# Item 0's tokens found in a pass of two values, and the routing weights worked out after the scaling of its rows

**Trace summary.** The page is one execution under the profiler, slowest core; times in us unless marked ns, Lnnn a source line. Parts: engine busy times, 40 slices in busy tenths (PEclk is TensorE's granted clock), DMA queues, the critical chain, the costliest instruction groups (busy, mean ns, idle before and its releaser), DMA issues.

```text
span 1504.9 us, 26328 instructions
## 1 busy us (share of the span) xinstructions
PE 1373.3 (91%) x8012; PEld 687.1 (46%) x8013; DVE 505.6 (34%) x1482; ACT 243.4 (16%) x408; POOL 129.0 (9%) x141
## 2 busy tenths in 40 slices
PE   6999999999499999999999899899989989887786
PEld 5997666679333434444433333333333333322222
DVE  5734443333533322323242222323322333223222
ACT  5422565221200000001010000100000000000000
POOL 1000001000011000000000110101011110100001
PEclk9999999999699999999999999999999999998899
DMA  9341032235477669999999999999999999999995
GB/s 305 100 131 34 14 98 79 70 108 224 182 287 303 245 256 406 373 401 347 417 353 415 410 414 403 409 416 409 414 408 411 409 410 415 411 411 412 416 415 213
DMA packets 94048, 464.91 MB, mean 309 GB/s; under 512 B 8488, under 2 KB 32968, under 8 KB 44856
## 3 DMA queue, kind: packets, MB, share of 16 engines
q1 hardware_dynamic: 81440, 434.14, 71.5%
q0 software_dynamic: 11696, 29.65, 7.5%
q10 hardware_dynamic: 872, 0.57, 0.1%
HBM read 449.23 MB, written 15.09 MB: 309 GB/s over the span
## 4 chain that ended last, share of the span: by engine, by line
DMA 43%; PE 26%; issue 2%; DVE 1%; SPq 1%; DVEq 0%; POOL 0%; ACT 0%; POOLq 0%; ACTq 0%
DMA ring<-in_w_gate_up_dram 22%; DMA ring<-in_w_down_dram 20%; PE PJ L1499 15%; PE SBK L1499 8%; PE TT L1552 1%; PE TT L1632 1%; DVE work L1147 0%; SPq L406 0%; PE SBK L1483 0%; SPq L353 0%; DVE work L1176 0%; DVE work L1178 0%; DVE work L1136 0%; SPq L403 0%; PE TT L1472 0%
## 5 line engine op out<-in xcount | busy, mean ns | idle before, releaser
L1499 PE MATMUL PJ<-ring,work 128*64 128x512 f32 (+2 forms) x3264 | 625.5, 535 | 72.2 <-DMA ring<-in_w_gate_up_dram 54.0
L1499 PEld LDWEIGHTS PJ<-ring,work 128*64 128x64 f32 (+2 forms) x3264 | 206.0, 133 | 420.4 <-issue 334.6
L1499 PE MATMUL SBK<-ring,work 128*64 128x512 f32 (+2 forms) x1632 | 295.8, 520 | 1.9 <-DVE work L1185 1.9
L1499 PEld LDWEIGHTS SBK<-ring,work 128*64 128x64 f32 (+2 forms) x1632 | 105.7, 131 | 187.9 <-issue 173.4
L1147 DVE COPY work<-PJ 128x256 f32<-128x256 f32 (+1 forms) x66 | 29.5, 488 | 281.0 <-PE PJ L1499 280.8
L526 POOL DMA_INDIRECT out_dram<-work,plan_i x42 | 66.2, 1576 | 606.5 <-issue 344.4
L737 ACT ACTIVATE work<-PJ 128x256 f32<-128x256 f32 (+1 forms) x66 | 25.4, 436 | 425.8 <-PE PJ L1499 425.8
L755 ACT ACTIVATE work<-SBK,plan_w 128x512 f32<-128x512 f32 (+2 forms) x42 | 27.7, 680 | 353.2 <-PE SBK L1499 353.2
L511 POOL DMA_INDIRECT work<-h_rows,plan_i x44 | 44.1, 1002 | 381.5 <-issue 184.7
L1287 PE MATMUL PJ<-w_hi,hT_hi 128*128 128x256 f32 x256 | 73.2, 286 | 0.0
L1287 PE MATMUL PJ<-w_lo,hT_hi 128*128 128x256 f32 x256 | 73.0, 285 | 0.0
(11 more groups left out here) (239 smaller groups left out, 1260.0 us busy)
## 6 DMA issues: line engine op xcount, KB each, us to landing
ring<-in_w_gate_up_dram SPq DMA_DIRECT2D x256, 1024.0 KB, 7.7
ring<-in_w_down_dram SPq DMA_DIRECT2D x128, 1024.0 KB, 7.3
raw<-in_w_in_dram SPq DMA_DIRECT2D x18, 1024.0 KB, 8.5
raw<-in_w_out_dram SPq DMA_DIRECT2D x4, 1024.0 KB, 6.8
work<-in_x_dram SPq DMA_DIRECT2D x4, 512.0 KB, 5.4
raw<-in_w_branch_b_dram SPq DMA_DIRECT2D x2, 1024.0 KB, 5.7
work<-rel_rows POOLq DMA_DIRECT2D x8, 256.0 KB, 3.6
raw<-in_w_branch_a_dram SPq DMA_DIRECT2D x2, 1024.0 KB, 5.5
```

What stands on the lines that cost most here:

```text
L1499: ins = mm(dst[j * b:(j + 1) * b, off + col:off + col + n], lhs[:, off + c * P + j_in * b:off + c * P + (j_in + 1) * b], w[:, j * W + col: ...
```

**Old kernel.**

| what | value |
|---|---|
| time, median of 3 | 1510.17 us (1508.66 to 1511.01) |
| profiled execution: time, span | 1506.58 us, 1504.9 us |
| PE busy, share of the span | 1373.3 us, 91% |
| DMA, share and rate, 420 to 440 us | 0.94, 338 GB/s |
| the same, 470 to 600 us | 0.82, 313 GB/s |
| the same, 600 to 772 us | 0.98, 382 GB/s |
| the same, 772 to 1505 us | 1.00, 400 GB/s |
| granted PE clock, 398 to 412, 412 to 420, 420 to 440 us | 0.50, 0.72, 1.00 |
| PE busy in 412 to 420, 420 to 440, 440 to 470 us | 8.00, 19.89, 25.88 us |
| last h2 rows issued to DRAM, first gather of item 0, its second | 392.8, 402.08, 403.43 us |
| last sorting matmul, item 0's transposes, its first weight matmul | 408.71, 408.86, 411.52 us |

**Task.**

```python
def moe(h, router_w, router_b, w_gate_up, b_gate_up, w_down, b_down):
    logits = (h @ router_w + router_b).astype(jnp.float32)
    top_v, top_i = lax.top_k(logits, TOP_K)          # TOP_K = 4 of 32 experts
    probs = jax.nn.softmax(top_v, axis=-1)           # the routing weights
    ...
    def expert_block(args):                          # a block of up to 128 tokens of one expert
        xb, e = args
        gu = xb @ w_gate_up[e] + b_gate_up[e]        # 1024 x 2048
        return clamped_swiglu(gu) @ w_down[e] + b_down[e]   # 1024 x 1024
    y_slots = lax.map(expert_block, (x_slots, blk_expert)).reshape(n_slots, D)
    y_assign = y_slots[dest] * w_sorted[:, None].astype(h.dtype)
    return jnp.zeros((T, D), h.dtype).at[tok_sorted].add(y_assign)
```

**Modification.** The eight operations that make the routing weights move from before the places to behind the scaling of item 0's rows. Item 0's plan becomes two: a first pass finds only its token numbers (two of the five values), and the old pass, now issued on TensorE behind the first two slots of item 0's up projection, finds its weights. The turning of the weights on TensorE moves behind that, and item 1's plan moves behind the third slot. The small arrays of the sorting move to other addresses, because `hits` is still needed.

```diff
--- before.py
+++ after.py
@@ -166,15 +166,15 @@
         prob = rt[:, 1120:1120 + TOPK * T].rearrange("p (t k) -> p t k", t=T)
         psum_t = rt[:, 1140:1140 + T]
         neg_t = rt[:, 1144:1144 + T]
-        at_place = rt[0:E, 1280:1280 + E]
-        key = rt[0:E, 1280 + E:1280 + 2 * E]
-        above = rt[0:E, 1280 + 2 * E:1280 + 3 * E]
+        at_place = rt[0:E, 1792:1792 + E]
+        key = rt[0:E, 1792 + E:1792 + 2 * E]
+        above = rt[0:E, 1792 + 2 * E:1792 + 3 * E]
         col_key, col_rank, col_back, col_place, col_first = (
-            rt[0:E, 1280 + 3 * E + n:1281 + 3 * E + n] for n in range(5))
-
-        by_expert, by_place = rt[0:E, 1384:1387], rt[0:E, 1387:1390]
-        full, has, item_e, item_b, item_n = (rt[0:E, 1392 + 4 * n:1396 + 4 * n] for n in range(5))
-        at_item = rt[0:E, 1416:1416 + 4 * LISTED].rearrange("p (b j) -> p b j", b=4)
+            rt[0:E, 1792 + 3 * E + n:1793 + 3 * E + n] for n in range(5))
+
+        by_expert, by_place = rt[0:E, 1896:1899], rt[0:E, 1899:1902]
+        full, has, item_e, item_b, item_n = (rt[0:E, 1904 + 4 * n:1908 + 4 * n] for n in range(5))
+        at_item = rt[0:E, 3 * TE:3 * TE + 4 * LISTED].rearrange("p (b j) -> p b j", b=4)
 
         xg = region(9, 0, 1024)
         yrow = region(9, 1024, 1024)
@@ -289,6 +289,7 @@
             sem(n) for n in ("counts_there", "places_ready", "place_cols", "cols_kept", "firsts_there", "items_hot",
                              "order_there", "ordered"))
 
+        rows_hot, rows_there, weight_made = sem("rows_hot"), sem("rows_there"), sem("weight_made")
         hot_ready, plan_there, plan_ready = sem("hot_ready"), sem("plan_there"), sem("plan_ready")
         gathered, xg_turned, xT_ready = sem("gathered"), sem("xg_turned"), sem("xT_ready")
         up_used, down_used, gs_ready, us_ready, turned, turned_read, g_ready, s_ready, hh_ready = (sem(n) for n in
@@ -1011,16 +1012,6 @@
                 nc.vector.tensor_reduce(chosen[:, :, :], hits.rearrange("p t k e -> p t e k"), AX_X,
                                         ALU.add).then_inc(chosen_ready, 1)
             dve.wait_ge(chosen_ready, 1)
-            dve.wait_ge(top_exp, T)
-            link(nc.vector.reciprocal(psum_t, psum_t))
-            link(nc.vector.tensor_tensor(prob, prob, psum_t.unsqueeze(2).to_broadcast([P, T, TOPK]), ALU.mult))
-            link(nc.vector.tensor_tensor(hits, hits, prob.unsqueeze(3).to_broadcast(all_ranks), ALU.mult))
-            link(nc.vector.tensor_reduce(weight, hits.rearrange("p t k e -> p t e k"), AX_X, ALU.add))
-            link(nc.vector.tensor_copy(vals[:, :, :, 2], weight))
-            link(nc.vector.tensor_tensor(hit, weight, vals[:, :, :, 2], ALU.subtract))
-            link(nc.vector.tensor_copy(vals[:, :, :, 3], hit))
-            link(nc.vector.tensor_tensor(vals[:, :, :, 4], hit, vals[:, :, :, 3], ALU.subtract))
-
             dve.wait_ge(counted, 1)
             link(nc.vector.tensor_tensor(place_a, tokn[:].unsqueeze(2).to_broadcast(be),
                                          SBK[:, 1, TE:TE + E].unsqueeze(1).to_broadcast(be), ALU.add))
@@ -1055,13 +1046,33 @@
                                                        copy_no[:, n_:n_ + 1], ALU.mult, ALU.add)
                 last.then_inc(plan_ready, 1)
 
-            PLAN_0 = made[0]
+            def rows_0(size):
+                blocks = SIZES[size]
+                for n_, (b, _) in enumerate(blocks):
+                    of_block = {128: slots_128[:, 0:P], 64: slots_64, 32: slots_32}[b]
+                    for t in range(T):
+                        nc.vector.tensor_scalar(onehot[:, n_, t, :], of_block, pos[:, t, 0:1], None, ALU.is_equal)
+
+            def indices_0(size):
+                blocks = SIZES[size]
+                for n_, (b, _) in enumerate(blocks):
+                    if b == P:
+                        last = nc.vector.tensor_copy(plan_i[:, 0:1], tok_f[:, 0:1])
+                    else:
+                        last = nc.vector.tensor_scalar(plan_i[:, n_:n_ + 1], tok_f[:, n_:n_ + 1], float(P // b),
+                                                       copy_no[:, 64 // b - 1:64 // b], ALU.mult, ALU.add)
+                last.then_inc(plan_ready, 1)
+
+
             n0 = load(dve, C_AT, S)
-            by_rows(dve, n0, lambda size: plan(0, size, 0, PLAN_0, 0))
-            made[0] += 1
+            by_rows(dve, n0, rows_0)
+            nc.vector.tensor_copy(val_e[:, :, 0:2], vals[:, :, 0, 0:2]).then_inc(rows_hot, 1)
+            dve.wait_ge(rows_there, 1)
+            link(nc.vector.tensor_reduce(tok_f[:], found_at.rearrange("p (b c) -> p b c", c=VALS)[:, :, 0:2], AX_X,
+                                         ALU.add))
+            by_rows(dve, n0, indices_0)
 
             dve.wait_ge(plan_ready, 1)
-            link(nc.vector.tensor_copy(plan_w[:, 2:4], plan_w[:, 0:2]))
             link(nc.vector.tensor_copy(plan_i[:, 2:4], plan_i[:, 0:2]))
 
 
@@ -1199,6 +1210,20 @@
 
             dve.wait_ge(gathered, 32)
             by_rows(dve, n0, turned_in(0))
+            dve.wait_ge(top_exp, T)
+            link(nc.vector.reciprocal(psum_t, psum_t))
+            link(nc.vector.tensor_tensor(prob, prob, psum_t.unsqueeze(2).to_broadcast([P, T, TOPK]), ALU.mult))
+            link(nc.vector.tensor_tensor(hits, hits, prob.unsqueeze(3).to_broadcast(all_ranks), ALU.mult))
+            link(nc.vector.tensor_reduce(weight, hits.rearrange("p t k e -> p t e k"), AX_X, ALU.add))
+            nc.vector.engine_nop().then_inc(weight_made, 1)
+            link(nc.vector.tensor_copy(vals[:, :, :, 2], weight))
+            link(nc.vector.tensor_tensor(hit, weight, vals[:, :, :, 2], ALU.subtract))
+            link(nc.vector.tensor_copy(vals[:, :, :, 3], hit))
+            link(nc.vector.tensor_tensor(vals[:, :, :, 4], hit, vals[:, :, :, 3], ALU.subtract))
+            nc.vector.tensor_copy(val_e[:, :, :], vals[:, :, 0, :]).then_inc(hot_ready, 1)
+            dve.wait_ge(plan_there, 1)
+            link(nc.vector.tensor_reduce(plan_w[:, 2:4], found_at.rearrange("p (b c) -> p b c", c=VALS)[:, :, 2:5],
+                                         AX_X, ALU.add))
             n1 = load(dve, N_AT + 1, S)
             plan_item(1, made[0], 0)
             B0 = made[0] + 2
@@ -1554,6 +1579,14 @@
                         last.then_inc(turned, 1)
                 return go
 
+            def turn_first(item):
+
+
+                return lambda size: turn(item, [0, 1] if size == 64 else [0])(size)
+
+            def turn_second(item):
+                return lambda size: None if size == 64 else turn(item, [1])(size)
+
             def down(item):
 
                 def go(size):
@@ -1585,23 +1618,24 @@
                 by_rows(pe, n, up_late(i))
                 pe.wait_ge(y_ready, i)
                 by_rows(pe, nn, turn_in(i + 1))
-                by_rows(pe, n, turn(i, [0]))
+                by_rows(pe, n, turn_first(i))
 
                 pe.wait_ge(gs_ready, i * 2 + 2)
                 pe.wait_ge(us_ready, i * 2 + 2)
                 with pe.If(i + 1 < items):
                     by_rows(pe, nn, up(i + 1, [0]))
-                by_rows(pe, n, turn(i, [1]))
+                by_rows(pe, n, turn_second(i))
                 with pe.If(i + 1 < items):
                     by_rows(pe, nn, up_early(i + 1))
                 by_rows(pe, n, down(i))
 
             n0 = load(pe, C_AT, S)
-            plan(0)
-
-            for t in range(T):
-                last = nc.tensor.transpose(TT[0:E, t * P:(t + 1) * P], weight[:, t, :], ident[:])
-            last.then_inc(weights_turned, 1)
+            pe.wait_ge(rows_hot, 1)
+            for n_ in range(2):
+                for t in range(T):
+                    last = mm(found_at[:, VALS * n_:VALS * n_ + 2], onehot[:, n_, t, :], val_e[:, t, 0:2], start=(t == 0),
+                              stop=(t == T - 1))
+            last.then_inc(rows_there, 1)
 
             pe.wait_ge(places_ready, 1)
             mm(TT[0:E, 512:515], at_place, by_expert, start=True, stop=True).then_inc(place_cols, 1)
@@ -1617,8 +1651,13 @@
             by_rows(pe, n0, turn_in(0))
             by_rows(pe, n0, up(0, [0]))
             by_rows(pe, n0, up(0, [1]))
+            plan(0)
+            pe.wait_ge(weight_made, 1)
+            for t in range(T):
+                last = nc.tensor.transpose(TT[0:E, t * P:(t + 1) * P], weight[:, t, :], ident[:])
+            last.then_inc(weights_turned, 1)
+            by_rows(pe, n0, up(0, [2]))
             plan(1)
-            by_rows(pe, n0, up(0, [2]))
             pe.wait_ge(ordered, 1)
             pe.wait_ge(wTe_ready, 1)
             pe.wait_ge(bd_in, 16)
```

**After the run.** The edit hardly moved the run time (+0.5%).

The changed kernel takes 1518.55 us (median of 6, 1515.93 to 1519.68), the kernel before beside it 1510.56 us: a ratio of 1.005, 95% interval 1.004 to 1.006, so about 8 us slower.

A forecast was written before the change was run, and what follows sets the result against it. VectorE was taken to bound the kernel between the logits and item 0's first weight matmul; the terms -3.0 + 0.4 + 0.9 + 0.5 + 1.2 summed to 0, so 1509.8 us, between 1506.3 and 1513.0.

The forecast's parts named there:

- no change: Whole kernel: time stays within 0.2% of before, 1509.8 us predicted; chance 0.75.
- the places would start about 3.0 us earlier: VectorE before item 0: 3.84 us leaves its chain, but the counts end at 392.53 us, so about 3.0 us is won.
- a second branch by size: Item 0's plan: now has a second branch by size, which gives back some 0.4 us, by estimate.
- a shift of PE's work there is carried to the end: PE from item 0: no slack until about 773 us, then the weight stream at full rate, so the shift carries through.
- had about 4 us in hand and moves along: Gather of item 0's rows: about 4 us in hand, and it moves along with the earlier start.
- the wait ahead of item 1's plan: PE before item 1's plan: VectorE's one-hot work of 3.6 us, partly covered, makes PE stand about 0.5 us.
- the one behind: PE at item 1's plan: uncovered read-out 0.6 us, as much again for the size PE loads; 1.2 us in the sum.
- The new work on PE: PE behind item 0's start: second pass 0.36 us and four weight transposes some 0.5 us; 0.9 us in the sum.
- its sum: Item 0 and item 1 on PE: -3.0 + 0.4 + 0.9 + 0.5 + 1.2, which is 0.
- the slower case: PE leaving the low clock: VectorE's eight operations and both plans stall it over 5 us, giving 1513.5 us; slower, chance 0.12.

**Why the prediction was wrong.**

The forecast was no change, 1509.8 us, with 1513.0 as the upper bound. The kernel became 8 us slower: 1518.55 against 1510.56 us, ratio 1.005 (1.004 to 1.006).

**The main cause.** The change makes TensorE stand twice, 1.38 and 1.33 us, with 0.4 us of small matmuls between, right behind item 0's third slot, because item 1's plan is now begun late and read with no matmul to cover it. The clock granted to PE then falls back from 2.4 to 1.2 GHz, and more waits follow further on. That it is the standing array and not the length of the waits is shown by a pair of kernels: with twenty otherwise useless transposes in the two waits the changed kernel took 1507.49 us (ratio to before 0.9981), with empty instructions in their place 1517.95 us (1.0047). The Trainium skill, "TensorE: Matmul & The Clock Gate", Part 1, says that the gate sets the clock by how busy PE has lately been; this pair agrees, with a granted clock of 1.00 in 420 to 440 us where PE was fed and 0.83 where it stood.

**What the prediction had right.** It said that the places would start about 3.0 us earlier, since the eight weight operations leave VectorE's chain: from the end of the choice they took 0.91 instead of 3.87 us. It gave back 0.4 us for a second branch by size and so expected 2.6 us at the first weight matmul; that came 2.9 us earlier, although the choice of experts ended 0.5 us later in that trace. (The branch shows as 0.37 us of idle on VectorE, but the idle ahead of item 0's one-hot matrix fell from 1.62 to 1.26 us.) It also said that a shift of PE's work there is carried to the end. That held: in the two profiles item 2's last five slots start 12.9 us apart and the spans differ by 12.5. (The medians differ by 8; the profiled execution of before was 4 us under its median.)

**The gather, misread.** The prediction said that the gather of item 0's rows had about 4 us in hand and moves along. It moved by 0.8 us only (402.08 to 401.26 us), while the token numbers that it needs were written 2.6 us earlier (398.91 instead of 401.46 us). In two further kernels with the changed front, one with the transposes in their old order and one with empty instructions in the waits, item 0's transposes waited 0.40 and 0.39 us for it. In the chain of waits of the first of them it stands behind the store of the rows to DRAM, which lands at 399.42 us. This cost at most 0.4 us here; it suggests that an earlier plan of item 0 would win little more.

**The waits, under-sized.** The prediction took 0.5 us for the wait ahead of item 1's plan and 1.2 us for the one behind. They are 1.38 and 1.33 us. The first was given more than its own figures make (3.6 us less 0.5 and 2.9 is 0.2). It was reckoned from the 3.6 us that VectorE had needed for item 1's plan; it now needs 4.6 us, from reading item 0's weights at 417.38 us to 421.98 us, 2.67 us of it in loads and branches where there had been 1.80. The new work on PE, reckoned 0.9 us, took 0.75 us (416.98 to 417.73).

**The clock, missing.** This is the step that failed: the prediction priced each wait by its own length, and its sum has no term for matmuls at the low clock behind a wait. The low clock stood only in its sentence on the slower case, as something PE was leaving. The waits send PE back: the bias matmuls took 3.22 us instead of 1.97 and the next slot 4.98 instead of 2.94. That is 3.3 us, more than the waits themselves, and more than all that the front had won. At item 1's row transposes the changed kernel is 4.0 us behind instead of even. Near 450 us its clock fell once more: eight transposes and the slot behind took 1.95 and 2.65 us instead of 1.20 and 1.94. That is not the change's alone: with 16 empty instructions added to the kernel before they took 1.95 and 2.67.

**The later waits, missing.** In the profiles of the changed kernel and of the one with empty instructions, PE also stands 4.16 and 4.03 us at the jump to item 2, and the next slot runs at 1.2 GHz for part of it (6.25 and 5.39 us instead of 3.70). With empty instructions a branch of PE's sequencer took 5.5 us there, with the waits filled at most 1.5. Counted from each one's first weight matmul, the kernel with empty instructions is 3.6 us behind the filled one at item 1's row transposes and 11.9 us at item 2's last slots. So roughly a third of their difference lies around the first low clock. The 8.3 us that come at items 1 and 2 are 4.8 us of stands (1.84 instead of 1.08 us, and 4.03 instead of 0) and 3.4 us of slots at the low clock (8.83 and 5.39 us instead of 7.13 and 3.70). The Trainium skill, "Runtime: NRT & Kernel Launch", Instruction fetch mechanics, says that a taken branch whose target isn't at hand makes the sequencer wait for a DMA fetch. The 5.5 us branch agrees. In the changed kernel no branch there was longer than 0.3 us and the sequencer stood 5.5 us between two neighbouring instructions, so that trace does not show it. Sixteen empty instructions in the kernel before, which moved the loop's code, left the time at 1510.48 us, and code of about the same length with and without array work in the waits took 1507.49 and 1517.95 us. So it is not the address alone. That a later and slower arrival at this jump meets the fetch badly is argued and not shown, and one trace speaks against low clock or lateness as its only source: with the transposes reordered alone, and no wait at 424 us, PE stood 2.35 us at item 1 (at 480.71 us; 0.92 before). Why it comes in one case and not in the other stays open.

**The transposes, overlooked.** The diff also turns both halves of a 64-token item's SwiGLU input in one go. No term of the sum had it. Alone it made the kernel faster, 1507.85 against 1510.38 us (0.9985, 0.9975 to 0.9994), partly by shortening PE's wait for the next item's scaled rows, from 0.92 to 0.44 us in one pair of items looked at. With PE standing in the front it was the reverse: 1518.55 with it, 1514.60 without, and only with it did the traces have the 4 us at the jump. With the waits filled it gained again, 1507.49 against 1512.24 us.

**The change without its flaw.** The idea of the front gained nothing by itself. With the waits filled and the transposes in their old order the kernel took 1512.24 us against 1509.77, ratio 1.0015 (1.0002 to 1.0028); with the transposes reordered in both, 1507.49 against 1507.85. In the profile of the first of these the first weight matmul is 3.9 us ahead of the kernel before, item 1's row transposes only 0.7: the second pass, the moved transposes and the two waits take back most of what VectorE won. The rest is lost behind the front, where item 2's last slots are 0.7 us late; why is open.

**What to carry to other kernels.**

When work moves off a vector engine's chain, look at what it used to cover on TensorE: waits of about a microsecond each can cost more than their length, because the matmuls that follow may run at the lower clock, here 3.3 us for 2.7 us of waits. Not every pair does it: in the kernel before, waits of 0.55 and 1.45 us at 445 to 448 us left the clock at 1.00. To find out whether a wait costs by its length or by the standing array, fill it with useless array work and, as the control, hold the same place with empty instructions. And price every hunk of a diff: the one without a term moved the time by 2.5 us alone, and by 4 us the other way together with the rest.

**What the runs showed that was not expected.**

Twenty useless 128x128 transposes, 2.6 us of array time, took 11 us off the changed kernel (1518.55 to 1507.49 us). With empty instructions in their place, a single branch of TensorE's sequencer took 5.5 us at a loop jump while the weight stream was running, where the same stretch of the filled kernel had none above 1.5 us. And the two parts of the change do not add up: the reordered transposes are worth -2.5 us alone and the rest +4.2 (1507.85 and 1514.60 against 1510.38), together they cost 8 instead of 1.7 us.
